# A hybrid decoder layer on eight cores: silus of four chains taken together with eight convolution accumulators, and the last rounds of the DeltaNet inverse on the non-zero parts

## The diff under test

Three parts. The accumulators of the convolution go from six to eight, and a silu waits until all four chains of its kind (q, k or v of a tile) have their taps. Round 5 of the inverse computes only rows 0 to 95 by columns 32 to 127 of the addition to R, and a 64x64 part of the next power; round 6 only a 64x64 part. GpSimd copies R whole into the result `Tt`, and the last addition overwrites the 64x64 part. The stated durations in the scheduler are changed with it.

```diff
-    acc = bufs(ph, "acc", 6, [128, 512], F32)
+    NACC = 8
+    acc = bufs(ph, "acc", NACC, [128, 512], F32)
...
+            four = [("t3", tt, k) for k in range(cc // 4 * 4, cc // 4 * 4 + 4)]
...
-                step(("si", tt, cc), "act", 630 * f, at + 0.2, [("t3", tt, cc)], table="silu")
+                step(("si", tt, cc), "act", 630 * f, at + 0.2, four, table="silu")
...
-        step(("q", c, 5), "pe", 1400, a, ready, banks=[("core", [("re", c, 5)]), ("core", [("le", c, 5)])])
-        step(("re", c, 5), "dve", 690, a, [("q", c, 5)])
-        step(("le", c, 5), "act", 600, a, [("q", c, 5)])
-        step(("q", c, 6), "pe", 800, a + 0.2, [("re", c, 5), ("le", c, 5), ("V", c - 3)], banks=[("core", [("re", c, 6)])])
-        step(("re", c, 6), "dve", 690, a + 0.2, [("q", c, 6), ("V", c - 3)])
+        step(("q", c, 5), "pe", 1100, a, ready, banks=[("core", [("re", c, 5)]), ("core", [("le", c, 5)])])
+        step(("re", c, 5), "dve", 550, a, [("q", c, 5)])
+        step(("le", c, 5), "act", 390, a, [("q", c, 5)])
+        step(("tc", c), "pool", 1200, a + 0.2, [("re", c, 5), ("V", c - 3)])
+        step(("q", c, 6), "pe", 450, a + 0.2, [("re", c, 5), ("le", c, 5)], banks=[("core", [("re", c, 6)])])
+        step(("re", c, 6), "dve", 420, a + 0.2, [("q", c, 6), ("tc", c)])
...
     def pe_q(c, r):
...
+        elif r == 5:
             for h in range(4):
-                ins = P.matmul(core_bank("q", c, r, i=2 if 1 <= r <= 4 else 1)[:, hs(h)], lhsT=M4[:, h, 0, :], rhs=L[:, hs(h)], start=True, stop=True)
+                P.matmul(core_bank("q", c, 5)[0:96, h * 96:(h + 1) * 96], lhsT=L[:, h * 128:h * 128 + 96], rhs=M4[:, h, 1, 32:128], start=True, stop=True)
+            for h in range(4):
+                ins = P.matmul(core_bank("q", c, 5, i=1)[0:64, h * 64:(h + 1) * 64], lhsT=M4[:, h, 0, 64:128], rhs=L[:, h * 128:h * 128 + 64], start=True, stop=True)
+        else:
+            for h in range(4):
+                ins = P.matmul(core_bank("q", c, 6)[0:64, h * 64:(h + 1) * 64], lhsT=L[64:128, h * 128:h * 128 + 64], rhs=M4[64:128, h, 1, 64:128], start=True, stop=True)
...
     def act_si(tt, cc):
-        A.wait_ge(*done("t3", tt, cc))
+        for k in range(cc // 4 * 4, cc // 4 * 4 + 4):
+            A.wait_ge(*done("t3", tt, k))
...
     def act_le(c, r):
+        if r == 5:
+            signal(A.activation(out=heads(Lt[c % 3][:])[64:128, :, 0:64], in_=core_bank("q", c, 5, i=1)[0:64, 0:256].rearrange("p (h t) -> p h t", h=4), func=AF.Copy), "le", c, 5)
...
     def dve_re(c, r):
         if r == 5:
-            signal(V.tensor_tensor(out=r_of(c), in0=heads(core_bank("q", c, 5)[:, :]), in1=r_of(c), op=ALU.add), "re", c, 5)
+            R = r_of(c)[0:96, :, 32:128]
+            signal(V.tensor_tensor(out=R, in0=core_bank("q", c, 5)[0:96, 0:384].rearrange("p (h t) -> p h t", h=4), in1=R, op=ALU.add), "re", c, 5)
         else:
-            signal(V.tensor_tensor(out=heads(Tt[c % 3][:]), in0=heads(core_bank("q", c, 6)[:, :]), in1=r_of(c), op=ALU.add), "re", c, 6)
+            V.wait_ge(*done("tc", c))
+            signal(V.tensor_tensor(out=heads(Tt[c % 3][:])[0:64, :, 64:128], in0=core_bank("q", c, 6)[0:64, 0:256].rearrange("p (h t) -> p h t", h=4), in1=r_of(c)[0:64, :, 64:128], op=ALU.add), "re", c, 6)
...
+    def pool_tc(c):
+        G.wait_ge(*done("re", c, 5))
+        if c >= 3:
+            G.wait_ge(*done("V", c - 3))
+        signal(G.tensor_copy(out=heads(Tt[c % 3][:]), in_=r_of(c)), "tc", c)
```

More of the change, by code:

```diff
@@ L425, in build_program @@
             old3 = convs[n - 3] if n >= 3 else None
-            old6 = convs[n - 6] if n >= 6 else None
+            old = convs[n - NACC] if n >= NACC else None
+            four = [("t3", tt, k) for k in range(cc // 4 * 4, cc // 4 * 4 + 4)]
             stg_free = [("t3",) + old3, ("ho",) + old3] if old3 else []
-            acc_free = [(("si",) if old6[1] in VC else ("mu",)) + old6] if old6 else []
+            acc_free = [(("si",) if old[1] in VC else ("mu",)) + old] if old else []
             step(("pj", tt, cc), "pe", 2100 * f, at, [("xnT", 4 * tt + 3)] + ahead + stg_free, banks=[("proj", [("st", tt, cc)])])
@@ L438, in build_program @@
                 m = v_n[tt, cc]
-                step(("si", tt, cc), "act", 630, at + 0.2, [("t3", tt, cc)] + ([("vT",) + vs[m - 2]] if m >= 2 else []), table="silu")
+                step(("si", tt, cc), "act", 630, at + 0.2, four + ([("vT",) + vs[m - 2]] if m >= 2 else []), table="silu")
                 step(("vT", tt, cc), "pe", 450, at + 0.3, [("si", tt, cc), ("gbt", tt)] + ([("X", end_of_tile(tt))] if tt >= 2 else []), banks=[("proj", [("vt", tt, cc)])])
@@ L947, in pe_q @@
                 P.matmul(core_bank("q", c, r, i=h // 2)[:, h % 2 * 256:(h % 2 + 1) * 256], lhsT=L[:, hs(h)], rhs=mr[:, h * 256:(h + 1) * 256], start=True, stop=True)
+        elif r == 0:
+            for h in range(4):
+                P.matmul(core_bank("q", c, 0)[:, hs(h)], lhsT=L[:, hs(h)], rhs=M4[:, h, 0, :], start=True, stop=True)
+        elif r == 5:
+            for h in range(4):
+                P.matmul(core_bank("q", c, 5)[0:96, h * 96:(h + 1) * 96], lhsT=L[:, h * 128:h * 128 + 96], rhs=M4[:, h, 1, 32:128], start=True, stop=True)
+            for h in range(4):
+                ins = P.matmul(core_bank("q", c, 5, i=1)[0:64, h * 64:(h + 1) * 64], lhsT=M4[:, h, 0, 64:128], rhs=L[:, h * 128:h * 128 + 64], start=True, stop=True)
         else:
             for h in range(4):
-                ins = P.matmul(core_bank("q", c, r)[:, hs(h)], lhsT=L[:, hs(h)], rhs=M4[:, h, 0 if r == 0 else 1, :], start=True, stop=True)
-        if r < 6:
+                ins = P.matmul(core_bank("q", c, 6)[0:64, h * 64:(h + 1) * 64], lhsT=L[64:128, h * 128:h * 128 + 64], rhs=M4[64:128, h, 1, 64:128], start=True, stop=True)
+        if r < 5:
             for h in range(4):
-                ins = P.matmul(core_bank("q", c, r, i=2 if 1 <= r <= 4 else 1)[:, hs(h)], lhsT=M4[:, h, 0, :], rhs=L[:, hs(h)], start=True, stop=True)
+                ins = P.matmul(core_bank("q", c, r, i=2 if r >= 1 else 1)[:, hs(h)], lhsT=M4[:, h, 0, :], rhs=L[:, hs(h)], start=True, stop=True)
         signal(ins, "q", c, r)
@@ L1303, in act_si @@
     def act_si(tt, cc):
-        a_ = acc[conv_n[tt, cc] % 6]
+        a_ = acc[conv_n[tt, cc] % NACC]
         c0 = first_col(tt, cc)
-        A.wait_ge(*done("t3", tt, cc))
+        for k in range(cc // 4 * 4, cc // 4 * 4 + 4):
+            A.wait_ge(*done("t3", tt, k))
         if cc in VC:
@@ L1393, in act_le @@
         A.wait_ge(*done("q", c, r))
-        signal(A.activation(out=Lt[c % 3][:], in_=core_bank("q", c, r, i=2 if r < 5 else 1)[:, :], func=AF.Copy), "le", c, r)
+        if r == 5:
+            signal(A.activation(out=heads(Lt[c % 3][:])[64:128, :, 0:64], in_=core_bank("q", c, 5, i=1)[0:64, 0:256].rearrange("p (h t) -> p h t", h=4), func=AF.Copy), "le", c, 5)
+        else:
+            signal(A.activation(out=Lt[c % 3][:], in_=core_bank("q", c, r, i=2)[:, :], func=AF.Copy), "le", c, r)
     def act_E2(c):
@@ L1591, in dve_tap @@
         c0 = first_col(tt, cc)
-        sg, ac = stg[n % 3], acc[n % 6]
+        sg, ac = stg[n % 3], acc[n % NACC]
         wc = 16 + cc * 4 + j
@@ L1597, in dve_tap @@
                 V.wait_ge(*done("hi", tt, cc))
-            if n >= 6:
-                V.wait_ge(*done("si" if convs[n - 6][1] in VC else "mu", *convs[n - 6]))
+            if n >= NACC:
+                V.wait_ge(*done("si" if convs[n - NACC][1] in VC else "mu", *convs[n - NACC]))
             signal(V.tensor_scalar(out=ac[:, c0:512], in0=sg[:, c0:512], scalar1=pp[:, wc:wc + 1], scalar2=None, op0=ALU.mult), "t0", tt, cc)
@@ L1651, in dve_re @@
         if r == 5:
-            signal(V.tensor_tensor(out=r_of(c), in0=heads(core_bank("q", c, 5)[:, :]), in1=r_of(c), op=ALU.add), "re", c, 5)
-        else:
-            if c >= 3:
-                V.wait_ge(*done("V", c - 3))
-            signal(V.tensor_tensor(out=heads(Tt[c % 3][:]), in0=heads(core_bank("q", c, 6)[:, :]), in1=r_of(c), op=ALU.add), "re", c, 6)
+            R = r_of(c)[0:96, :, 32:128]
+            signal(V.tensor_tensor(out=R, in0=core_bank("q", c, 5)[0:96, 0:384].rearrange("p (h t) -> p h t", h=4), in1=R, op=ALU.add), "re", c, 5)
+        else:
+            V.wait_ge(*done("tc", c))
+            signal(V.tensor_tensor(out=heads(Tt[c % 3][:])[0:64, :, 64:128], in0=core_bank("q", c, 6)[0:64, 0:256].rearrange("p (h t) -> p h t", h=4), in1=r_of(c)[0:64, :, 64:128], op=ALU.add), "re", c, 6)
     def dve_in(c):
@@ L1918, in pool_q2 @@
         c0 = first_col(tt, cc)
-        a_ = acc[conv_n[tt, cc] % 6][:, c0:512]
+        a_ = acc[conv_n[tt, cc] % NACC][:, c0:512]
         G.wait_ge(*done("si", tt, cc))
@@ L1933, in pool_mu @@
         d3 = dst[:, :].rearrange("p (b h t) -> p b h t", h=4, t=128)[:, c0 // 128:4, cc % 4, :]
```

(4 more changed lines are left out.)

## The computation

```python
qkv = silu(causal_dwconv(concat([dq, dk, dv]), dn_conv_w))        # 12 chains of 128 channels
cq, ck, cv = split(qkv, ...)
q_a, k_a = l2_norm(cq), l2_norm(ck);  v_a = cv                    # 4 heads of 128
...
lower = where(strict, einsum('bhnid,bhnjd->bhnij', k_beta, k) * decay, 0.0)
sol = triangular_solve(eye + lower, rhs, lower=True, unit_diagonal=True)
...   # scan over the chunks: state, output; then attention, output projection, FFN
```

## Where the time went without the edit

| | before |
|---|---|
| time, median of 3 runs | 2047.6 us (2040.86 to 2048.05) |
| profiled execution, its own time | 2054.95 us |
| its span, slowest core | 2053.4 us |
| busy over the whole span: PE / DVE / ACT / POOL | 86% / 71% / 69% / 17% |
| spans of the eight cores | 2036.1 to 2053.4 us |
| granted TensorE clock of the cores, share of full speed | 0.940 to 0.950 |

### Its profile

The page is one execution under the profiler, slowest core; times in us unless marked ns, Lnnn a source line. Parts: engine busy times, 40 slices in busy tenths (PEclk is TensorE's granted clock), DMA queues, the critical chain, the costliest instruction groups (busy, mean ns, idle before and its releaser), DMA issues.

```text
span 2053.4 us, 40984 instructions; the slowest of 8 cores (2036.1 to 2053.4 us)
## 1 busy us (share of the span) xinstructions
PE 1763.6 (86%) x10572; PEld 980.8 (48%) x10572; DVE 1464.8 (71%) x2650; ACT 1407.1 (69%) x2478; POOL 345.1 (17%) x501
## 2 busy tenths in 40 slices
PE   3787887788888888788888888888887999999998
PEld 2566666555656757533332222222233555565554
DVE  3788877878787785423458787878755888687676
ACT  4877769687878687445679999999933544364343
POOL 2431222323333143200020000000001200010000
PEclk9799878999999989799989999999998999999999
DMA  8321010101010003253262000000079941251221
GB/s 193 52 73 63 11 53 12 53 9 55 1 53 2 22 1 60 41 108 89 62 102 46 1 1 2 1 1 1 8 204 231 190 133 62 80 122 62 93 86 60
DMA packets 67486, 128.41 MB, mean 63 GB/s; under 512 B 26306, under 2 KB 38594, under 8 KB 65220
## 3 DMA queue, kind: packets, MB, share of 16 engines
q1 hardware_dynamic: 42324, 86.43, 14.2%
q0 software_dynamic: 24944, 39.37, 11.4%
HBM read 110.57 MB, written 34.60 MB: 71 GB/s over the span
## 4 chain that ended last, share of the span: by engine, by line
PE 51%; DVE 14%; ACT 14%; issue 12%; DMA 6%; POOL 1%; SPq 1%; DVEq 1%; ACTq 0%; POOLq 0%
PE upps L1207 11%; PE downps L1219 7%; PE pO L1137 6%; PE slot L1116 4%; ACT PT L1480 4%; DVE acc L1603 4%; PE projps L848 3%; PE dfps L1055 3%; PE coreps L947 3%; PE coreps L953 3%; DMA xr<-xl 2%; DVE PaP L1781 2%; DMA turn_in<-kTd 1%; PE dfv L1076 1%; PE coreps L950 1%
## 5 line engine op out<-in xcount | busy, mean ns | idle before, releaser
L1480 ACT ACTIVATE PT<-slot 128x1024 bf16<-128x1024 f32 x368 | 343.4, 1049 | 8.8 <-PE slot L1116 4.5
L1532 ACT ACTIVATE uacc<-upps,pp_s 128x384 f32<-128x384 f32 (+1 forms) x264 | 164.3, 634 | 235.7 <-PE upps L1207 225.8
L1841 DVE SCALAR_TENSOR_TENSOR uacc<-upps,pp_s,uacc 128x384 f32<-128x384 f32 (+1 forms) x528 | 270.5, 569 | 20.7 <-ACT uacc L1532 20.4
L1137 PE MATMUL pO<-PT,Vd 128*128 128x512 bf16 (+3 forms) x832 | 244.0, 375 | 21.1 <-DVE raw L1793 19.6
L1603 DVE SCALAR_TENSOR_TENSOR acc<-stg,pp_s,acc 128x512 f32<-128x512 f32 (+1 forms) x252 | 221.3, 886 | 8.3
L848 PE MATMUL projps<-xnT,wbuf 128*128 128x512 bf16 (+2 forms) x832 | 209.4, 401 | 7.8 <-ACT rsb L1321 3.2
L1781 DVE TENSOR_TENSOR PaP<-PaP,PT 128x1024 bf16<-128x1024 bf16 x240 | 175.5, 731 | 21.6 <-ACT PT L1480 2.4
L1116 PE MATMUL slot<-qTd,kTd 64*128 64x512 bf16 (+3 forms) x832 | 159.7, 376 | 25.6 <-ACT PT L1480 23.6
L1219 PE MATMUL downps<-Wd,act 128*128 128x512 bf16 x704 | 155.8, 382 | 3.7 <-DVE act L1851 3.4
L1207 PE MATMUL upps<-hnT,wup 128*128 128x386 bf16 (+1 forms) x1056 | 155.7, 309 | 2.1 <-DVE uacc L1841 2.1
L1116 PEld LDWEIGHTS slot<-qTd,kTd 64*128 64x128 bf16 x832 | 47.3, 93 | 198.7 <-issue 197.2
(11 more groups left out here) (235 smaller groups left out, 3317.9 us busy)
## 6 DMA issues: line engine op xcount, KB each, us to landing
out<-ht SPq DMA_DIRECT2D x48, 512.0 KB, 5.2
ht<-out SPq DMA_DIRECT2D x32, 512.0 KB, 4.1
xt<-xl SPq DMA_DIRECT2D x21, 512.0 KB, 4.2
xs<-xnT SPq DMA_DIRECT2D x8, 1024.0 KB, 4.8
xr<-xl SPq DMA_DIRECT2D x16, 512.0 KB, 5.8
wbuf<-w_in POOLq DMA_DIRECT2D x56, 128.0 KB, 4.1
Wd<-w_down POOLq DMA_DIRECT2D x22, 256.0 KB, 13.5
wup<-w_up POOLq DMA_DIRECT2D x16, 352.0 KB, 36.1
```

What stands on the lines that cost most here:

```text
L1137: ins = P.matmul(pO[:, m * 512 + off:(m + 1) * 512], lhsT=Vd[:, kb * 512 + hp * 128:kb * 512 + (hp + 1) * 128], rhs=PT[p % NPT][:, m * 512 ...
L1480: A.activation(out=PT[p % NPT][:], in_=slot(("S", p))[:], func=AF.Exp, scale=0.125).then_inc(at_act.sem, 1)
L1532: A.activation(out=uacc[n % 3][w][:, 0:N], in_=up_ps[(2 * n + w) % 6][:, 2:N + 2], func=AF.Identity, scale=pp[:, wc + 2:wc + 3], bias=pp[: ...
L1841: V.scalar_tensor_tensor(out=uacc[n % 3][w][:, 0:N], in0=up_ps[(2 * n + w) % 6][:, j:j + N], scalar=pp[:, wc + j:wc + j + 1], in1=uacc[n % ...
```

## Forecast, written ahead of the run

No engine alone was taken as the limit: TensorE, VectorE and ScalarE are busy 660, 637 and 619 of 810 us, and the chain hops between them. The sum was 2048 - 10 - 11 - 3 + 4 = 2028 us, range 2004 to 2052 us.

## Timing with the edit

Change in run time: -0.41%.

| | before | changed |
|---|---|---|
| time, median of 20 runs | 2048.2 us | 2041.1 us |
| ratio of the changed kernel to before, 95% interval | | 0.9959 (0.9949 to 0.997) |
| profiled execution, its own time | 2054.95 us | 2043.73 us |
| its span, slowest core | 2053.4 us (core 2) | 2042.2 us (core 5) |
| last product with the inverse (`pe_V` of chunk 31) begins, mean of eight cores | 855.0 us | 848.5 us |

The change is faster by 0.41%, about 8 us, where 20 us were forecast; 2041 us lies in the range of 2004 to 2052 us, but the gain is less than half of the one named. (The ratio leaves disturbed executions out, the medians do not.) The last row shows 6.5 us of gain when the DeltaNet stage ends. The two profiled executions differ by more, 11.2 us; the rest of that lies in the stages behind, which the change does not touch, and the one of before (2055 us) lies above its median.

What follows compares the result with a forecast made beforehand.

Steps and rivals of the forecast that it cites:

- TensorE's products: Inverse rounds 5 and 6: products of 128 columns fall to 96 or 64, chain loses 7 to 13 us, 10 summed.
- The shorter additions and copy: Inverse rounds 5 and 6: shorter additions and copy give perhaps 3 us.
- GpSimd's copy: End of the inverse: last addition waits for GpSimd's new copy, about 1.4 us each; 4 us taken as loss.
- The inverse's three terms: Rounds 5 and 6 of the inverse: products 10 us and shorter additions and copy 3 us gained, GpSimd's copy 4 us lost.
- Silu's loads: ScalarE, silus of q, k, v: grouping by four spares 42 table loads, 54 us of work, a fifth gained, 11 us.
- the strongest way to a slower end: First silu waits for three more chains' taps; if the recurrence runs dry at eight tile borders, 32 us lost, near 2060 us.

## Looking back

### Why the prediction was right about the inverse and wrong about the silus

The forecast was 2028 us, 20 us less than before; measured were 2041 us, 0.9959 of before, about 8 us less. **The main cause of the outcome: the narrower last rounds of the inverse gave the whole gain (8.4 us: with whole widths put back at an unchanged order the kernel took 1.000 of the time before), and the grouping of the silus gave nothing (0.9959 with it, 0.9954 with the inverse's part alone), because the grouped order itself cost about 12 us, as much as its spared table loads were worth or more.**

- *TensorE's products: 7 to 13 us of the chain, from a fall of their durations by a quarter to a half.* The fall was smaller: 128 to 96 columns brought 303 to 280 ns, 128 to 64 columns 289 to 236 and 303 to 240 ns, 8 to 21%, or (23 + 53 + 63) ns x 128 = 18 us of TensorE's work.
- *The shorter additions and copy: 3 us.* VectorE's additions went from 688 to 547 and from 683 to 406 ns, ScalarE's copy from 605 to 377: 13 and 7 us of work in 32 chunks; what they gave in time was not measured apart from the products.
- *GpSimd's copy: 4 us against it, by a subtraction of 1371 ns.* The copy takes 732 ns, and the last addition never waited for it (1.0 us idle in 32 additions, all by TensorE). The inverse's three terms summed to 9 us, and the inverse's part alone measured 0.9954, 9.4 us: right in sum, but in part by luck, since a cost that did not come and a gain put too high cancel. The widths, products and additions together, were worth 8.4 and 7 us in two different orders, where 13 stood in the sum.
- *Silu's loads: 42 loads, 54 us of ScalarE, a fifth of it gained, 11 us.* The count was right: 101 loads became 59, and ScalarE was busy 565 instead of 619 of 810 us. The price was at best near: taking 78 loads (100 us) out of the kernel before with the order unchanged gave 15 us, 15%; for 54 us an estimate by that share is 8 us. But taking 32 of the 55 loads out of the kernel with the groups alone gave 12 us too, which leaves some 2 us (uncertain by about 6) for those that grouping spares.
- *The failed step* is that the silu term stood in the sum with no cost of its own. The wait for the fourth chain was named, but only as the strongest way to a slower end, with 32 us, and not as a term of the sum. With a plain copy in place of the silus of q, k and v in both kernels, so without their table loads, the grouped order was 12 us slower than the old one (0.9986 against 0.9928). So the likely case held a loss at least as large as its gain: beside the narrow inverse the grouping made 0.9959 of 0.9954, about 1 us slower (uncertain by about 4) instead of 11 us faster. The grouping alone, with the old inverse, even took 1.0047, 10 us more than before.

What grouping does to the keys shows on GpSimd. The rows are its squares of the keys (sqb) and its normalised keys (kT), start and duration, of the sixth tile: first the kernel before, where the first tap starts at 480.4 us,

```profile
485.89 1.47 POOL L1923 TENSOR_TENSOR sqb<-acc 128x512 bf16<-128x512 f32 x1 [1.50 <-ACT acc L1313]
...
487.78 1.03 POOL L1923 TENSOR_TENSOR sqb<-acc 128x512 bf16<-128x512 f32 x1
...
492.35 2.96 POOL L1934 TENSOR_TENSOR kT<-acc,rsb 128x512 bf16<-128x512 f32 x2
...
496.28 2.48 POOL L1923 TENSOR_TENSOR sqb<-acc 128x512 bf16<-128x512 f32 x2
...
504.86 2.50 POOL L1934 TENSOR_TENSOR kT<-acc,rsb 128x512 bf16<-128x512 f32 x2
```

then the changed kernel (its slowest core, another one), where it starts at 477.2 us:

```profile
491.82 4.09 POOL L1941 TENSOR_TENSOR sqb<-acc 128x512 bf16<-128x512 f32 x3 [1.46 <-ACT acc L1328]
...
496.32 1.04 POOL L1941 TENSOR_TENSOR sqb<-acc 128x512 bf16<-128x512 f32 x1
...
499.46 4.62 POOL L1952 TENSOR_TENSOR kT<-acc,rsb 128x512 bf16<-128x512 f32 x3
...
504.76 1.26 POOL L1952 TENSOR_TENSOR kT<-acc,rsb 128x512 bf16<-128x512 f32 x1
```

Before, two keys are finished while the taps of the other two run (the first square 5.5 us after the first tap). Grouped, nothing is squared for 14.6 us, and then four squares and four products stand in one row on GpSimd, behind the last tap. From the first tap to the last key it is 27.0 us before and 28.8 us now. Over all tiles and cores, from the first copy of a key's projection out of PSUM to the last normalised key: 31.1 us before, 34.6 us changed, 34.2 us with the groups alone; without silu loads 30.6 us in the old order and 33.4 us in groups.

That this lateness is what cost the 12 us is not shown, and the traces speak against it. In the tile shown, TensorE takes up the keys some 25 us after they are ready, before and after alike:

```profile
532.03 0.39 PE L898 MATMUL coreps<-cb_s,kT 128*128 128x128 bf16 x4
...
532.28 0.39 PE L901 MATMUL coreps<-cb_s,kT 128*128 128x128 bf16 x4
```

Only in the first three tiles are they used within 3 us of being ready (mean of eight cores, before and changed), and there TensorE stood idle before a tile's first use of its keys for 5.3 us in the first tile and 1.7 us in the third of the changed kernel, 0.6 and 0.0 us before; even so that first use in the first tile came at 75.6 us, against 77.4 before. Nor does the time from copy to last key put the kernels in their order: with whole widths put back into the changed kernel it is 34.8 us, longer than the 34.2 us of the groups alone, and yet that kernel is 10 us faster.

What is shown of the groups' cost is the wait at run time: with each silu waiting for its own chain alone, in the changed kernel's order, the time was 0.9934 of before, 5 us better, and the 18.6 us in which ScalarE had stood idle in front of the loads were gone. The keys came hardly earlier for it (34.3 instead of 34.6 us), so the gain did not come through them. The remainder, if the noise leaves one, would lie with the order planned under the four-chain condition or with the eight accumulators; neither was tried by itself.

The Trainium skill, "ScalarE: Activation LUTs", section "Table sets: the hidden batching unit", has the rule to batch activation calls by set. Here the loads fell as the rule has it (42 fewer), and the time did not: the batch waits for its last member.

What stays open: why the groups alone end 10 us behind the same groups with the list scheduler's new stated durations and whole widths (1.0047 against 1.000), where TensorE, VectorE and ScalarE do the same work. Only the order and a GpSimd copy with its wait differ; which of the moved steps does it was not tried. The traces show where it arises: when the product with the inverse of chunk 27 begins (of 0 to 31) the groups alone are 0.8 us ahead, and at chunk 31 they are 7.6 us behind (mean of eight cores).

### What to carry to other kernels

Batching saves a switch, but the batch's first member waits for its last: put that wait into the sum beside the saving, not among the risks. A cause seen in one tile has to be held against when its result is used: keys that are ready 25 us early need not cost anything by coming 2 us later. Where a planner fixes the order, undo each half of a change at a held order before crediting it; another order, with one more copy, moved this kernel by 10 us. A cost put in where the plan did not reckon with it (51 of 58 us came through) says little about what the same cost is worth where the plan had hidden it (15 of 100 us).

### What the runs showed of the hardware

- A table load took 1283 ns, and the neighbours close up on it: with loads put back, the activation before ended at 520.09 us, the load ran from 520.10, and the next activation began at 521.39 us. The Trainium skill, "ScalarE: Activation LUTs", section "What ACT_TABLE_LOAD costs", gives about 1283 ns for the load and some 1380 ns of drain, 2.66 us a switch. The load agrees; of the drain these rows show nothing, and the measurement decides.
- The f32 products of this stage hardly followed their width, as means at a granted clock of 0.88 to 0.90: at 64 columns 236 to 240 ns, at 96 columns 280, at 128 columns 285 to 303; half the columns saved a fifth.
- TensorE's clock did not follow the kernel's time. From 50 to 850 us the granted clock was 0.90 on most cores before, 0.88 to 0.89 in the changed kernel, 0.87 to 0.89 both with the groups alone and with the inverse alone (10 us slower and 9 us faster than before), 0.85 to 0.87 with the loads put back, and 0.89 to 0.91 with no silu loads at the old order; it is a mean of stretches at 1.2 and at 2.4 GHz. A lower clock would fit that TensorE's busy time fell by only 7 us where its narrower products gave up 18. What lowered it, and whether it cost time of its own, was not tried.
